# Router logits by feature block in five PSUM banks, ranks in six bf16 products, block counts in two operations, table load moved

## The edit

The router's product goes feature block by feature block, with the logits of each token tile in a PSUM bank of its own (banks 3 to 7) that VectorE reads together; the transposes wait for that read from the third group on. The choice is also written in bf16, padded to six tiles of 8 columns, and the ranks come from one product with the triangular matrix over 48 columns and five with ones, whose moving operand repeats one tile by a stride of zero. The block counts compare each count with five levels at once and sum. The scratch of the router moves to another region, so that ScalarE no longer waits for the gates before its table load and the first splits. Lines that only rename `wk` to `rs` are left out.

```diff
+        rs = flat[:, 10240:12288]
-        before32 = wk[:, 1664:1664 + P]
+        ones16 = rs[:, 1664:1728].bitcast(BF16)
+        chosen16 = rs[:, 1728:1752].bitcast(BF16)
+        level5 = rs[:, 1760:1765]
+        over5 = rs[:, 1792:1832].rearrange("p (e j) -> p e j", j=5)
+        rt_ps = ps[:, 3 * 512:8 * 512].rearrange("p (t c) -> p t c", t=5)[:, :, 0:NE]
...
         def router_pe(pe):
-            for t in range(5):
-                for k in range(KT):
-                    if t == 0:
-                        pe.wait_ge(S["hi_ready"], 3 * KT + k + 1)
-                    mm = nc.tensor.matmul(ps[:, t * NE:(t + 1) * NE], hT[:, k, t * P:(t + 1) * P], rt[:, k, :],
+            for k in range(KT):
+                pe.wait_ge(S["hi_ready"], 3 * KT + k + 1)
+                for t in range(5):
+                    mm = nc.tensor.matmul(rt_ps[:, t], hT[:, k, t * P:(t + 1) * P], rt[:, k, :],
                                           start=(k == 0), stop=(k == KT - 1))
             mm.then_inc(S["rt_logits"], 1)
             for g in range(10):
+                if g == 2:
+                    pe.wait_ge(S["rt_read"], 1)
                 if g == 7:
                     pe.wait_ge(S["rt_chosen"], 1)
-                    for t in range(6):
-                        for u in range(min(t + 1, 5)):
-                            mm = nc.tensor.matmul(ps[:, t * NE:(t + 1) * NE], before32 if u == t else ones[:, :],
-                                                  chosen[:, u * NE:(u + 1) * NE], start=(u == 0), stop=(u == min(t, 4)))
+                    nc.tensor.matmul(ps[:, 0:6 * NE], before[:, :], chosen16, start=True, stop=False)
+                    for u in range(5):
+                        mm = nc.tensor.matmul(ps[:, (u + 1) * NE:6 * NE].rearrange("p (t e) -> p t e", e=NE), ones16,
+                                              chosen16[:, u * NE:(u + 1) * NE].unsqueeze(1).to_broadcast([P, 5 - u, NE]),
+                                              start=False, stop=(u == 4))
                     mm.then_inc(S["rt_rank"], 1)
...
         def router_dve(dve):
-            nc.vector.tensor_copy(before32, before[:, :])
+            nc.vector.tensor_copy(ones16, ones[:, :])
+            nc.vector.memset(chosen16, 0.0)
+            dve.drain()
+            nc.vector.tensor_scalar(level5, count_up[:, 0:5], float(CAP), 0.5, ALU.mult, ALU.add)
             dve.wait_ge(S["rt_logits"], 1)
-            nc.vector.tensor_copy(wk[:, 0:5 * NE], ps[:, 0:5 * NE])
+            nc.vector.tensor_copy(lg3, rt_ps).then_inc(S["rt_read"], 1)
...
-            ts(chosen, at_e, float(TOP), None, ALU.is_lt).then_inc(S["rt_chosen"], 1)
+            ts(chosen16[:, 0:5 * NE], at_e, float(TOP), None, ALU.is_lt).then_inc(S["rt_chosen"], 1)
+            ts(chosen, at_e, float(TOP), None, ALU.is_lt)
...
-            ts(blocks, count, 0.5, None, ALU.is_gt)
-            for j in range(1, -(-T // CAP)):
-                ts(t0, count, CAP * j + 0.5, None, ALU.is_gt)
-                dve.drain()
-                tt(blocks, blocks, t0, ALU.add)
-                dve.drain()
+            tt(over5, count.unsqueeze(2).to_broadcast([P, NE, 5]), level5.unsqueeze(1).to_broadcast([P, NE, 5]), ALU.is_gt)
+            dve.drain()
+            nc.vector.tensor_reduce(blocks, over5, AX.X, ALU.add)
+            dve.drain()
...
         def moe_act(act):
-            act.wait_ge(S["slots_ready"], 1)
             nc.scalar.preload_act_table_set("silu_and_others")
...
             for t in range(5):
                 act.wait_ge(y_back[t], 32)
+                if t == 0:
+                    act.wait_ge(S["slots_ready"], 1)
```

More of the change, by code:

```diff
@@ L169, in build @@
             y_free y_stored oh_ready tab_mm tab_ready xk_mm xk_free diag_ready rt_logits rt_shift rt_exp rt_chosen
-            rt_rank slots_ready hrow_copied hrow_stored y_scaled y_summed c_padded row_in row_exp row_scanned
+            rt_rank rt_read slots_ready hrow_copied hrow_stored y_scaled y_summed c_padded row_in row_exp row_scanned
             spread_ready spread_free_v spread_free_a conv_sq conv_sum conv_r ssq_out rstd_ready
@@ L1685, in build @@
         hf = hT[:, :, :].rearrange("p a b -> p (a b)")
[L1686 to L1693, removed]
-        before32 = wk[:, 1664:1664 + P]
+        rs = flat[:, 10240:12288]
+        lg3 = rs[:, 0:5 * NE].rearrange("p (t e) -> p t e", t=5)
+        ge3 = rs[:, 64:64 + 5 * NE].rearrange("p (t e) -> p t e", t=5)
+        chosen = rs[:, 128:128 + 5 * NE]
+        cmp = rs[:, 256:256 + 5 * 64].rearrange("p (t e f) -> p t e f", t=5, e=NE)
+        ceq = rs[:, 640:640 + 5 * 64].rearrange("p (t e f) -> p t e f", t=5, e=NE)
+        nth = [rs[:, 1024 + 64 * c:1024 + 64 * c + 5 * NE] for c in range(2)]
+        at_e = rs[:, 1152:1152 + 5 * NE]
+        picked = [rs[:, 1216 + 64 * c:1216 + 64 * c + 5 * NE] for c in range(4)]
+        ones16 = rs[:, 1664:1728].bitcast(BF16)
[3 more added lines that the diff above has]
+        rt_ps = ps[:, 3 * 512:8 * 512].rearrange("p (t c) -> p t c", t=5)[:, :, 0:NE]
         count_up = vt[:, 0:CAP]
@@ L1764, in router_act @@
             act.wait_ge(S["rt_shift"], 1)
-            nc.scalar.activation(wk[:, 64:64 + 5 * NE], wk[:, 0:5 * NE], ACT.Exp,
+            nc.scalar.activation(rs[:, 64:64 + 5 * NE], rs[:, 0:5 * NE], ACT.Exp,
                                  bias=par[:, 1, C_ZERO:C_ZERO + 1]).then_inc(S["rt_exp"], 1)
@@ L1788, in router_dve @@
             dve.drain()
-            tt(wk[:, 256:576], wk[:, 256:576], wk[:, 640:960], ALU.add)
+            tt(rs[:, 256:576], rs[:, 256:576], rs[:, 640:960], ALU.add)
             dve.drain()
@@ L1792, in router_dve @@
             dve.drain()
-            ts(chosen, at_e, float(TOP), None, ALU.is_lt).then_inc(S["rt_chosen"], 1)
+            ts(chosen16[:, 0:5 * NE], at_e, float(TOP), None, ALU.is_lt).then_inc(S["rt_chosen"], 1)
+            ts(chosen, at_e, float(TOP), None, ALU.is_lt)
             for c in range(2):
                 ts(nth[c], at_e, float(c), None, ALU.is_equal)
-            blocks, base, end, t0 = (small[:, 32 + NE * j:40 + NE * j] for j in range(4))
+            blocks, base, end = (small[:, 32 + NE * j:40 + NE * j] for j in range(3))
             numbers = small[:, 0:BLOCKS]
@@ L1836, in router_dve @@
             dve.wait_ge(S["rt_exp"], 1)
-            tt(wk[:, 64:64 + 5 * NE], wk[:, 64:64 + 5 * NE], chosen, ALU.mult)
+            tt(rs[:, 64:64 + 5 * NE], rs[:, 64:64 + 5 * NE], chosen, ALU.mult)
             dve.drain()
@@ L1840, in router_dve @@
             for c in range(2):
-                tt(picked[2 + c], nth[c], wk[:, 64:64 + 5 * NE], ALU.mult)
+                tt(picked[2 + c], nth[c], rs[:, 64:64 + 5 * NE], ALU.mult)
             dve.drain()
```

## The computation

```python
def _moe(h, router, w1, w3, w2):
    logits = (h @ router).astype(jnp.float32)          # 640 x 8, depth 1024
    top_v, top_i = lax.top_k(logits, TOP_K)            # TOP_K = 2 of 8 experts
    top_w = jax.nn.softmax(top_v, axis=-1)
    gates = jnp.sum(jax.nn.one_hot(top_i, N_EXPERTS, dtype=jnp.float32) * top_w[..., None], axis=-2)
    out = jnp.zeros_like(h)
    for e in range(N_EXPERTS):
        out = out + gates[..., e:e + 1].astype(h.dtype) * _swiglu(h, w1[e], w3[e], w2[e])
    return out
```

## Baseline

| | |
|---|---|
| time, median of 3 runs | 2448.89 us (2447.66 to 2449.43) |
| span of the profiled execution | 2445.5 us |
| TensorE busy | 2182.3 us (89%) |
| VectorE busy | 1592.7 us (65%) |
| ScalarE busy | 1094.5 us (45%) |
| chain that ended last | PE 76%, DVE 13%, ACT 5%, DMA 2% |

### Profiler output for the unedited kernel

How to read it: one execution, slowest core, us unless ns; L and a number is a source line. 1 busy time by engine, 2 the same in 40 slices (tenths; PEclk the granted TensorE clock), 3 DMA queues, 4 the chain that set the end, 5 groups by cost and what they waited for, 6 DMA issues and landing times.

```text
span 2445.5 us, 52023 instructions
## 1 busy us (share of the span) xinstructions
PE 2182.3 (89%) x22734; PEld 1372.9 (56%) x22734; DVE 1592.7 (65%) x2501; ACT 1094.5 (45%) x1400; POOL 84.2 (3%) x94
## 2 busy tenths in 40 slices
PE   2999988777989999998999988887879999999894
PEld 1566678755545555554566678755554454444442
DVE  3656545577355454456746545586469999988796
ACT  3333412346142222213333422365347878877683
POOL 0000000000000000000000000000000111100001
PEclk7999979889989999999999979888869999999897
DMA  8210010052143435121211010010069999998895
GB/s 311 78 56 34 8 39 4 32 226 92 70 172 121 173 146 233 53 87 35 78 53 36 1 46 4 19 55 1 1 278 403 406 406 406 405 403 347 331 372 213
DMA packets 58290, 381.23 MB, mean 156 GB/s; under 512 B 7280, under 2 KB 8432, under 8 KB 16592
## 3 DMA queue, kind: packets, MB, share of 16 engines
q1 hardware_dynamic: 46704, 321.01, 33.4%
q0 software_dynamic: 11360, 56.89, 6.0%
HBM read 362.41 MB, written 15.47 MB: 155 GB/s over the span
## 4 chain that ended last, share of the span: by engine, by line
PE 76%; DVE 13%; ACT 5%; DVEq 2%; DMA 2%; issue 1%; SPq 1%; ACTq 0%; POOL 0%; PEldq 0%
PE ps L147 11%; PE ps L148 11%; PE ps L149 11%; PE ps L1983 7%; PE ps L1957 5%; PE ps L1959 5%; PE ps L1958 5%; PE ps L320 2%; PE ps L1259 2%; PE ps L1255 2%; PE ps L1243 1%; DVE att L1576 1%; PE ps L1512 1%; PE ps L1265 1%; DVE work L260 1%
## 5 line engine op out<-in xcount | busy, mean ns | idle before, releaser
L147 PE MATMUL ps<-scan,work 128*128 128x512 f16 (+1 forms) x1024 | 286.6, 304 | 40.1 <-DVE work L260 32.8
L148 PE MATMUL ps<-scan,work 128*128 128x512 f16 (+1 forms) x1024 | 287.7, 304 | 0.0
L149 PE MATMUL ps<-scan,work 128*128 128x512 f16 (+1 forms) x1024 | 284.3, 303 | 0.0
L1941 DVE SCALAR_TENSOR_TENSOR work<-ring,work 128x2048 f16<-128x2048 f32 x68 | 154.1, 2287 | 21.3 <-ACT work L1937 21.3
L1664 DVE SCALAR_TENSOR_TENSOR xT<-ps,mod,xT 128x128 f32<-128x128 f32 x208 | 102.3, 544 | 96.0 <-PE ps L149 96.0
L147 PEld LDWEIGHTS ps<-scan,work 128*128 128x128 f16 x1024 | 100.8, 98 | 112.3 <-issue 32.2
L147 PE MATMUL ps<-pj,scan 128*128 128x128 f16 (+1 forms) x544 | 152.2, 304 | 10.4 <-DVE pj L495 7.4
L1941 DVE SCALAR_TENSOR_TENSOR scan<-ring,scan 128x2048 f16<-128x2048 f32 x68 | 155.5, 2288 | 8.4 <-ACT scan L1937 8.4
L1941 DVE SCALAR_TENSOR_TENSOR pj<-hT,pj 128x2048 f16<-128x2048 f32 x68 | 152.5, 2284 | 6.3 <-ACT pj L1937 6.3
L148 PE MATMUL ps<-pj,scan 128*128 128x128 f16 (+1 forms) x544 | 154.9, 304 | 0.0
L260 DVE SCALAR_TENSOR_TENSOR work<-ring,work 128x2048 f16<-128x2048 f32 x52 | 118.5, 2288 | 55.8 <-ACT work L253 55.3
(11 more groups left out here) (416 smaller groups left out, 5081.4 us busy)
## 6 DMA issues: line engine op xcount, KB each, us to landing
ring<-in_e SPq DMA_DIRECT2D x136, 1024.0 KB, 8.4
hT<-in_e SPq DMA_DIRECT2D x68, 1024.0 KB, 8.0
ring<-in_d SPq DMA_DIRECT2D x33, 1024.0 KB, 6.5
ring<-in_wmod SPq DMA_DIRECT2D x24, 1024.0 KB, 9.3
ring<-in_win SPq DMA_DIRECT2D x24, 1024.0 KB, 4.9
pj<-in_wmod POOLq DMA_DIRECT2D x12, 1024.0 KB, 7.0
hT<-in_wmod POOLq DMA_DIRECT2D x12, 1024.0 KB, 15.9
yslots<-pj POOLq DMA_DIRECT2D x17, 512.0 KB, 8.6
```

What stands on the lines that cost most here:

```text
L147: nc.tensor.matmul(out, w[0], x[0], start=start, stop=False)
L148: nc.tensor.matmul(out, w[0], x[1], start=False, stop=False)
L149: return nc.tensor.matmul(out, w[1], x[0], start=False, stop=stop)
L1941: nc.vector.scalar_tensor_tensor(msplit(n)[1], mring(n), W_SCALE, msplit(n)[0], ALU.mult, ALU.subtract).then_inc(S["m_used"], 1)
```

## A guess before measuring

The prediction took one serial chain from the second layer's last norm to its experts as the bound. Gains of 3.4, 3.9 and 1.75 us made 9.1 us, less 0.3 us gives 8.8 us and 2440.1 us, range 2437.3 to 2443.5.

## Measured

The kernel needs nearly the same time, 0.38% less.

| | before | changed |
|---|---|---|
| time, median of 5 runs | 2448.89 us (2445.62 to 2449.62) | 2439.18 us (2437.22 to 2442.70) |
| ratio, 95% interval | | 0.9962 (0.9952 to 0.9973) |
| span of the profiled execution | 2445.5 us | 2437.1 us |
| TensorE / VectorE / ScalarE busy | 2182.3 / 1592.7 / 1094.5 us | 2178.5 / 1592.5 / 1094.9 us |
| first router product (R) | 1762.25 us | 1764.12 us |

The change took 9.7 us (0.4%) off. This offset is not the chance of one profile: R lies at 1763.9 to 1764.7 us in the two profiles of the changed kernel and the four with one part of it altered, and at 1762.3 to 1762.4 us in the kernel before and the one with three parts put back. Why is not known.

A forecast was written before the change was run, and what follows sets the result against it.

The forecast's parts named there:

- Logits: Second layer's router product: TensorE, fed block by block, never waits, 17.3 us for 80 instructions; gain 3.4 us.
- Ranks: Rank products after the choice: six one-pass products take 0.3 to 0.5 us instead of 4.38 us; gain 3.9 us.
- Block counts: Counts after the ranks: two dependent operations take about 0.6 us instead of 2.39 us; gain 1.75 us.
- Stores, stream and gather crowding each other: Ahead of the experts: activation stores come closer to weight loads and gather; 0.3 us taken off the gain.
- Table load and early splits: ScalarE's work before the experts: doing it earlier gives nothing, as the first expert product waits for the gather.
- Passed to the end one for one: Expert stage: weight stream and gather move up by 9.1 us, and with DMA and TensorE full the shift reaches the end.
- main counter-argument: Expert stage: stores overlap stream, gather waits, clock rises later, first blocks lose over 9 us; about 2450 us; slower by over 0.2%: 0.02.

## Looking back

### Why the prediction was right

The main cause is the shorter serial chain ahead of the expert stage, passed to the end one for one. From the first router product to the first expert product the time fell from 51.08 to 41.17 us (9.91 us), and the 632 us behind it stayed (632.17 to 631.81 us). With the router's order, the rank products and the block counts put back together, the first stretch was 51.07 us again and the time was 0.9998 of the kernel before (0.9989 to 1.0007). The forecast was 2440.1 us; 2439.18 us was measured. That they agree within 1 us is in part luck. The terms of the forecast add up to 8.8 us, the stretch to the first expert product lost 9.91 us. Against that the code ahead of the router, which the forecast took as unchanged, ended 1.87 us later in the profile, and five timed runs of the changed kernel alone spread over 5.5 us.

- **Logits, 3.4 us forecast.** It said that TensorE, fed block by block, would never wait: 80 instructions at 0.216 us, 17.3 us. It took 17.23 us, and the gain was 3.5 us. With the old order put back alone, writing five banks all the same, it was 20.7 us again, the first expert product came 3.6 us later and the kernel took 2443.95 us.
- **Ranks, 3.9 us forecast.** The gain was 4.2 us. From the choice to the counts it took 4.91 us before and 0.69 us after. The forecast allowed 0.3 to 0.5 us for the six small products; the chain of waits has only 0.12 us of them, as the first ones ran while the transposes ended. With the fp32 products put back alone the kernel took 2444.23 us.
- **Block counts, 1.75 us forecast.** The gain was 1.5 us: the two operations and their waits took 0.85 us up to the start of the next step, where the forecast had 0.6 us. This is the one gain that was counted too high.
- **Stores, stream and gather crowding each other, forecast to cost 0.3 us.** This step had the wrong sign, and it is the largest miss of the sum: the gather took 0.7 us less, 8.38 us instead of 9.09 us. The stores did come closer: in the trace's DMA packets the last of them ends 1.8 us after SyncE began the stream, and 0.4 us before it in the kernel before. But the gather's length went with the lead of the weight stream over it. SyncE began the stream 3.5 us before the gather's issue in the kernel before, and 3.1 us before it in the changed one; with the rank products put back the lead was 3.3 us and the gather took 8.98 us, and with the stream held back until 4.1 us after the gather's issue, the gather landed in 4.4 us. No run changed a lead of about 3 us by itself, so for the 0.7 us the reason is argued, not shown. SyncE began 1.4 us after the experts of the blocks were written, against 1.0 us before. In the changed kernel the last store was issued only 0.3 us before that moment, in the other 1.6 us; whether this is the reason was not tried. The Trainium skill, page "DMA: Bandwidth & Descriptors", section "Queues, rings and completion order", says that each DMA engine takes the queues that have work in turn, packet by packet. The trace agrees as far as it goes: the gather, in another queue than the weights, was issued after the sixth weight tile and landed 8.38 us later, when the stream's packets had filled three of the six.
- **Table load and early splits, forecast to give nothing.** As good as right. With ScalarE's wait put back alone, the first expert product came 0.27 us later, and the path of the gates ended last instead of the gather's. The time was 2440.90 us, 1.7 us above the changed kernel's, with intervals that overlap. In the kernel with the three parts put back, where the splits were early too, they gave nothing. The reason given, that only the gather holds the first expert product, is too simple: in the shortened kernel the path over gates, table load and splits, with its wait left in, ends 0.3 us later than the gather's.
- **Passed to the end one for one.** Right for the change as a whole: 632.17 and 631.81 us behind the first expert product. Which of the two full resources, TensorE or DMA, holds the stage is not shown. Starting only the weight stream later, with the gather in place, moved the first expert product by 7.19 us and the time by 9.7 us, to 2448.89 us. So both gather and stream have to come early; here both hung on the same counts and moved together.

The forecast's main counter-argument, that the clock would rise later because gaps fall elsewhere, did not come true for this kernel, but the traces show the effect. In the four kernels with one part altered the stretch behind the first expert product was 634.3 to 634.9 us instead of 631.8 us, and their granted clock in the first 6 us of the stage was 0.50 to 0.60, against 0.77 in the changed kernel and 0.74 in the kernel before. So up to 3 us, a third of the gain, can hang on it. Whether the altered part or chance sets the moment is open. The Trainium skill, page "TensorE: Matmul & The Clock Gate", Part 1, says that the activity monitor runs free of the kernel, so that the number of slow matmuls differs from run to run. The five timed runs of the changed kernel, 2435.4 to 2440.9 us at mean clocks of 0.933 to 0.930, agree with that. They don't show it for a single gap.

### What to carry to other kernels

Short, dependent steps between two long stages are worth their full length when everything in the later stage waits for them. Here 9.9 us came from 51 us of such steps and nearly nothing from the stage of 632 us behind. Order a product by the operand that arrives in pieces, so that the engine has work for every piece. Replace many small fp32 products of 0 and 1 by a few bf16 ones. And count from a common event in both traces: here 1.87 us ahead of the changed code would have hidden a fifth of the gain. Compare a profiled execution with its kernel's median as well: two of the profiles here are of executions 2.3 us above it.

### What the runs showed of the hardware

- A transfer of 512 KB gathered by GpSimd took 9.1 us when the weight stream began 3.5 us ahead of it, 9.0 us at 3.3 us ahead, 8.4 us at 3.1 us ahead, and 4.4 us when the stream began 4.1 us behind it.
- TensorE was busy through all 17.23 us of the router's product, and its granted clock stayed at 0.50, the 1.2 GHz level. It rose during the 4.6 us of transposes that followed (0.69 in the mean), and in the kernel before the 40 small instructions of the rank products behind them ran at 1.00, 0.11 us each.
- The gap ahead of the expert stage cost more or less by when the clock came back: 22 or 15 instructions in the 6 us behind it.
